# Order of weight splits, squares and a diagonal around two norms of a decoder layer

### What does this kernel compute?

```python
h = modulate(rms_norm(x, norm_ffn1[l]), mod[:, 0, 0], mod[:, 0, 1])
x = x + 0.5 * mod[:, 0, 2][:, None, :] * swiglu(h, w_ffn1_in[l], w_ffn1_out[l])
h = modulate(rms_norm(x, norm_mix[l]), mod[:, 1, 0], mod[:, 1, 1])
...
x = x + mod[:, 1, 2][:, None, :] * (merged @ w_out[l])
h = modulate(rms_norm(x, norm_ffn2[l]), mod[:, 2, 0], mod[:, 2, 1])
x = x + 0.5 * mod[:, 2, 2][:, None, :] * swiglu(h, w_ffn2_in[l], w_ffn2_out[l])
```

### What does the change do?

In the last round of FFN 1's down projection ScalarE makes the last weight split ahead of the square of tile 6 (the same order comes to FFN 2's last round, which has no squares). At the end of the mixer the first FFN 2 chunk is split in two parts of 1024 columns, and ScalarE does this ahead of square 5; VectorE subtracts part by part. Last, VectorE builds the diagonal of the first half of the second norm directly after its roots, and takes half tile (6, 1) behind it.

```diff
                 load_table(7, ACT.Sqrt)
-                for c in range(4):
-                    if c < 3:
-                        mix_split(21 + c)
-                    else:
-                        split(FIRST_CHUNK[1] // 2, 0, IN_ELEMS, (pe_used, FFN_USED[1] - 1))
+                def next_high():
+                    act.wait_ge(raw_in[0], 16 * (FIRST_CHUNK[1] // 2 + 1 - RAW_LATER[0]))
+                    act.wait_ge(pe_used, FFN_USED[1] - 1)
+                    n = IN_ELEMS // 2
+                    for part in range(2):
+                        nc.scalar.activation(w_hi[0][:, n * part:n * part + n], w_raw[0][:, n * part:n * part + n], ACT.Copy)\
+                            .then_inc(hi_done if part else half_hi_done, 1)
+                for c in range(3):
+                    mix_split(21 + c)
...
-                    if c == 3:
-                        break
                     for g in range(2):
                         m = 2 * c + g
+                        if m == 5:
+                            next_high()
                         act.wait_ge(out_evac, KD + m + 3)
                         square_x(m, SQUARES_BY_POOL[1] + m)
...
-                        if s % 2:
-                            m = 2 * i + s // 2
-                            act.wait_ge(out_evac, KD * 2 * f + m + 3)
-                            if f == 0:
-                                square_x(m, m)
+                        if last and s == 1:
+                            continue
+                        if s:
+                            m = 2 * i + s // 2 - (last and s == 2)
+                            if last or s % 2:
+                                act.wait_ge(out_evac, KD * 2 * f + m + 3)
+                                if f == 0:
+                                    square_x(m, m)
...
             def norm_ffn2():
+                n = IN_ELEMS // 2
+                for part in range(2):
+                    dve.wait_ge(hi_done if part else half_hi_done, FIRST_CHUNK[1] + 1 if part else 3)
+                    cols = slice(n * part, n * part + n)
+                    last = nc.vector.tensor_tensor(w_lo[0][:, cols], w_raw[0][:, cols], w_hi[0][:, cols].bitcast(F32),
+                                                   ALU.subtract)
+                last.then_inc(lo_done, 1)
                 gain_cols(2)
...
                 norm_var(2, 0)
-                norm_rsqrt(2, 0)
+                norm_diag(2, 0)
                 dve.wait_ge(tail_done, 4)
                 half_out(6, 1, 4, out_evac)
-                norm_diag(2, 0, False)
                 dve.wait_ge(rstd_wide, 3)
...
-                for c in range(4):
-                    if c < 3:
-                        mix_split(21 + c)
-                    else:
-                        split(FIRST_CHUNK[1], 0, IN_ELEMS)
+                for c in range(3):
+                    mix_split(21 + c)
```

More of the change, by code:

```diff
@@ L1331, in norm_rsqrt, with norm_diag @@
                 link(rsqrt_cols(2 * (l - 1) + hf + 2, slice(2 * hf, 2 * hf + 2)))
-            def norm_diag(l, hf, rsqrt=True):
+            def norm_diag(l, hf):
                 cols = slice(2 * hf, 2 * hf + 2)
-                if rsqrt:
-                    norm_rsqrt(l, hf)
+                norm_rsqrt(l, hf)
                 nc.vector.tensor_tensor(diag[:, hf, :].rearrange("p (t q) -> p t q", t=2),
```

### What does the profiler show before the change?

How to read it: one execution, slowest core, us unless ns; L and a number is a source line. 1 busy time by engine, 2 the same in 40 slices (tenths; PEclk the granted TensorE clock), 3 DMA queues, 4 the chain that set the end, 5 groups by cost and what they waited for, 6 DMA issues and landing times.

```text
span 1082.1 us, 13106 instructions
## 1 busy us (share of the span) xinstructions
PE 1050.4 (97%) x5086; PEld 885.0 (82%) x5086; DVE 530.6 (49%) x718; ACT 370.3 (34%) x519; POOL 70.1 (6%) x56
## 2 busy tenths in 40 slices
PE   3999999999999999998999999999999999999998
PEld 2888888888888899897888887898888888888887
DVE  5765555564663274677565455474333333322221
ACT  6633232323222144574444443334232323222211
POOL 0000000000000000851000004200000000000000
PEclk9999999999999999998999999999999999999999
DMA  9765555554763322121121122322323222222222
GB/s 353 285 243 191 193 194 189 199 184 168 246 235 123 117 87 101 71 89 68 40 78 41 76 78 78 117 79 78 114 80 112 81 105 88 91 82 83 104 87 98
DMA packets 28878, 138.62 MB, mean 128 GB/s; under 512 B 3248, under 2 KB 3504, under 8 KB 21168
## 3 DMA queue, kind: packets, MB, share of 16 engines
q1 hardware_dynamic: 28848, 138.23, 35.3%
HBM read 136.12 MB, written 2.10 MB: 128 GB/s over the span
## 4 chain that ended last, share of the span: by engine, by line
PE 87%; DVE 5%; POOL 3%; ACT 2%; issue 1%; DMA 1%; SPq 1%; DVEq 0%; POOLq 0%; ACTq 0%
PE bank L450 28%; PE bank L451 27%; PE bank L452 27%; PE bank L794 2%; DMA ada_first<-w_ada 1%; POOL window L1947 1%; ACT w_hi L894 1%; DVE w_lo L1290 1%; PE bank L810 1%; DVE qk_tok L1533 1%; POOL u_pad L1953 1%; PE bank L776 1%; POOL window L1952 1%; POOL h L1976 0%; DVE mvar L1639 0%
## 5 line engine op out<-in xcount | busy, mean ns | idle before, releaser
L450 PE MATMUL bank<-h_hi,w_hi 128*128 128x512 f32 (+1 forms) x976 | 373.6, 383 | 3.7 <-DVE h_lo L1480 2.8
L451 PE MATMUL bank<-h_hi,w_lo 128*128 128x512 f32 (+1 forms) x976 | 370.8, 380 | 0.0
L452 PE MATMUL bank<-h_lo,w_hi 128*128 128x512 f32 (+1 forms) x976 | 370.7, 380 | 0.0
L1290 DVE TENSOR_TENSOR w_lo<-w_raw,w_hi 128x2048 fp32r<-128x2048 f32 (+3 forms) x94 | 192.9, 2052 | 159.6 <-ACT w_hi L894 159.6
L450 PEld LDWEIGHTS bank<-h_hi,w_hi 128*128 128x128 f32 x976 | 184.3, 189 | 41.0 <-DVE h_lo L1480 3.2
L452 PEld LDWEIGHTS bank<-h_lo,w_hi 128*128 128x128 f32 x976 | 184.2, 189 | 34.8
L451 PEld LDWEIGHTS bank<-h_hi,w_lo 128*128 128x128 f32 x976 | 184.3, 189 | 33.7
L894 ACT ACTIVATE w_hi<-w_raw 128x2048 fp32r<-128x2048 f32 (+3 forms) x94 | 160.9, 1712 | 113.8 <-PE bank L452 63.5
L450 PE MATMUL bank<-act_hi,w_hi 128*128 128x512 f32 (+1 forms) x374 | 141.2, 378 | 0.5 <-DVE w_lo L1290 0.5
L452 PE MATMUL bank<-act_lo,w_hi 128*128 128x512 f32 (+1 forms) x374 | 140.8, 377 | 0.0
L451 PE MATMUL bank<-act_hi,w_lo 128*128 128x512 f32 (+1 forms) x374 | 140.8, 377 | 0.0
(11 more groups left out here) (189 smaller groups left out, 912.0 us busy)
## 6 DMA issues: line engine op xcount, KB each, us to landing
w_raw<-w_ffn_in SPq DMA_DIRECT2D x41, 1024.0 KB, 4.8
ada_raw<-w_ada SPq DMA_DIRECT2D x56, 512.0 KB, 5.1
w_raw<-w_ffn_out SPq DMA_DIRECT2D x32, 704.0 KB, 4.0
w_raw<-w_mix SPq DMA_DIRECT2D x19, 1024.0 KB, 4.8
ada_first<-w_ada SPq DMA_DIRECT2D x16, 512.0 KB, 12.7
w_raw<-w_ffn_in SPq DMA_DIRECT2D x6, 512.0 KB, 12.7
w_raw<-w_mix SPq DMA_DIRECT2D x3, 896.0 KB, 4.4
x_tok<-x_rows SPq DMA_DIRECT2D x4, 512.0 KB, 6.6
```

The costliest lines, as they stand in the source:

```text
L450: nc.tensor.matmul(dst, a_hi, b_hi, start=start, stop=False)
L451: nc.tensor.matmul(dst, a_lo, b_hi, start=False, stop=False)
L452: return nc.tensor.matmul(dst, a_hi, b_lo, start=False, stop=stop)
L1290: nc.vector.tensor_tensor(w_lo[slot][:, 0:size], w_raw[slot][:, 0:size], w_hi[slot][:, 0:size].bitcast(F32), ALU.subtract).then_inc(lo_don ...
```

### How fast was the old version?

| what | value |
|---|---|
| time, median of 3 (range) | 1082.01 us (1081.8 to 1082.19) |
| the profiled execution's own time | 1083.97 us |
| its span in the profile | 1082.1 us |
| granted clock of TensorE, mean | 0.995 |
| TensorE / VectorE / ScalarE / GpSimd busy | 97% / 49% / 34% / 6% |
| end of FFN 1: ScalarE starts square 6, then the last split | 371.76, 372.30 us |
| the same: VectorE takes down tile 6 (`x`), makes the last `w_lo` | 370.98, 373.69 us |
| end of the mixer: VectorE takes output tile 5; ScalarE squares it | 701.70, 702.49 us |
| the same: `w_lo` of the first FFN 2 chunk, start and duration | 704.96, 2.29 us |

### Faster or slower?

Change in run time: -0.18%.

The changed kernel took 1080.79 us (median of 16 runs, 1079.64 to 1083.19) against 1082.87 us for the kernel before in the same sessions (16 runs). The ratio is 0.9982, 95% interval 0.9975 to 0.9989: 1.95 us less, between 1.2 and 2.7 us. The forecast from 1082.0 us was 1079.9 us, 2.1 us less, in a range from 1079.1 to 1081.3 us.

A forecast was written before the change was run, and what follows sets the result against it. The prediction took TensorE, busy for 97% of the span, to bound the kernel almost everywhere. Its terms, 1.3 + 0.3 + 0.5 = 2.1 us off 1082.0, gave 1079.9 us, range 1079.1 to 1081.3.

The forecast's parts named there:

- first norm: weight split ahead of square 6: First norm: the split starts 1.3 us earlier (371.0 instead of 372.30), more than covering TensorE's 0.5 us wait.
- second norm: first FFN 2 chunk in two parts, ahead of square 5: Second norm: high half starts at 701.7, low half ends near 705.1, TensorE's sum begins near 709.0, 1.3 us earlier.
- second norm: diagonal ahead of the half tile: Second norm: the diagonal, no longer behind a half tile (0.48 us), is ready before TensorE reaches it, 0.3 us more.
- The split at the mixer's end: Ahead of the second norm: first half tile off the path, second ready about 707.4, 0.2 us of the wait left.
- the term of 1.3 us: Second norm: TensorE's sum of the squares begins near 709.0 instead of 710.33, cutting its 1.5 us wait.
- The two small waits: TensorE's 0.5 us wait for a low weight half (first norm) and 0.3 us for the diagonal (second norm) both go.
- TensorE's wait of 0.9 us for the last square of the first norm: First norm: this 0.9 us wait starts from TensorE's own half tile and stays.
- the moved squares would not delay a sum: Moved squares end on GpSimd near 705.6, before they are needed; delays outweighing the gain would give about 1083 us.

### Why was the prediction right?

The main cause of the 1.95 us (interval 1.2 to 2.7) is that TensorE waits less at the two norms: its waits of 0.5 us for a low weight half and of 0.3 us for the diagonal are gone, and its wait of 1.5 us for the summed squares is 0.5 us. Counted in the traces from a mark just ahead of each norm (VectorE takes down tile 6, or output tile 5) to a matmul of TensorE behind it, with each part of the change built alone, these are worth, in us:

| part | forecast | measured in the trace |
|---|---|---|
| first norm: weight split ahead of square 6 | 0.5 | 0.73 |
| second norm: first FFN 2 chunk in two parts, ahead of square 5 | 1.3 | 0.94 |
| second norm: diagonal ahead of the half tile | 0.3 | 0.53 |
| sum | 2.1 | 2.2 |

What bounds the kernel: the forecast said TensorE, so that only a shortened wait of TensorE counts and what is won there is carried to the end. That held. From the second spread of the second norm (723.56 us before, 719.73 after) to the end both kernels took 358.6 us.

The split at the mixer's end: the forecast had ScalarE start as output tile 5 is taken, the low half end 3.4 us later and the first half tile go off the path, with TensorE's sum of the squares 1.3 us earlier. The order was right and the two times were close: the high half starts 0.06 us after output tile 5 is taken, and the low half ends 3.51 us after it. The step that failed is the term of 1.3 us, which measured 0.94, and in it what stands between the low half and the half tile. VectorE's small gain operation took 1.26 us instead of 0.16, because GpSimd's add of square 5, moved by the same change, now falls on it. So the half tile was taken only 4.72 us after output tile 5, and the sum came 7.69 us after it (8.63 in the kernel before). With that add cut to 16 of its 512 columns the gain operation took 0.18 us, the half tile was taken at 3.65 us and the sum came at 7.36; with the gain operation moved ahead of the low parts the sum came at 7.35 us, 1.28 us earlier than in the kernel before. So the missing 0.35 us of the 1.3 are this collision. The forecast looked only at whether GpSimd's add would be done before it is needed (it put the end 3.9 us after output tile 5; it was 4.66), not at what the add holds up, nor at what holds up the add. The trace of the kernel before shows such collisions in the mixer, at 440 and at 486 us; their rows stand in the last section.

The two parts matter, and not only as an overlap of ScalarE and VectorE: with the chunk in one piece ahead of square 5 the sum came only 0.15 us earlier than before. The low half then ended 4.30 us after output tile 5 instead of 3.51; GpSimd's add lasted 2.80 us, until 1.15 us after it, and the gain operation ended with the add.

The two small waits: the forecast priced them at the idle time that the profile gives, 0.5 and 0.3 us, and both were too small. The order of FFN 1's last round alone brought 0.73 us; the diagonal's place alone 0.53 us, and 0.55 us on top of the split. Idle time is counted from the end of the last matmul, and a matmul of 256 columns is shown to end 0.28 us after its start while the next one in a running stream starts after 0.12 us. The starts around the 0.48 us wait were 0.76 and 0.23 us apart, 0.75 us more than two steps of the stream; those around the 0.28 us wait were 0.55 us apart (712.88 and 713.43), 0.43 us more than a step, and the matmul behind it took 0.48 us instead of 0.38.

TensorE's wait of 0.9 us for the last square of the first norm was said to stay, since it starts from TensorE's own half tile. It stayed at 0.9 us. That the moved squares would not delay a sum was right at the first norm, where GpSimd's add and the gain operation collide as well (2.21 and 1.26 us, against 1.29 and 0.16) but are done 3.7 us before the next half tile.

So the total came out right partly by luck, as two errors met: 0.35 us too much in one term, 0.45 us too little in the two others. The time was forecast at 1079.9 us, between 1079.1 and 1081.3; the median of 1080.79 us stands beside 1082.87 us for the kernel before in the same sessions, 0.9 us above the value that the forecast started from. From that value the same 2.1 us would have given 1080.8 us.

### What carries over to other kernels?

Price a wait of TensorE from the starts of the matmuls on both sides of it, against their spacing in the running stream, and not by the idle time of the row; for products of 256 columns the idle time left out a quarter of a microsecond of each wait here. When an operation of GpSimd is moved, look at what VectorE does in the same stretch: keep operations with two SBUF operands out of it, above all a small one that stands ahead of something on the path, and make small constants (here the gain) before the crowded stretch. The trace of the kernel as it is may show the price already: look for one shape of VectorE operation that takes longer wherever GpSimd runs.

### What did the runs show of the hardware?

GpSimd's adds and VectorE's operations on two SBUF operands ran one after the other. A 512-column add takes 1.29 to 1.30 us alone; beginning within `w_lo` it took 1.92 us (two parts of 1024 columns) and 2.80 us (one of 2048), each time ending 1.15 us after `w_lo`; an add of 16 columns took 0.93 us. In turn an operation of 8 columns behind `w_lo` took 1.26 us for 0.16. A VectorE operation with one tile in PSUM and one in SBUF kept its 0.48 us in the middle of such an add. The mixer of the kernel before has the same pattern, where GpSimd's add (POOL) again ends 1.15 us after `w_lo`:

```profile
440.23 2.29 DVE L1290 TENSOR_TENSOR w_lo<-w_raw,w_hi 128x2048 fp32r<-128x2048 f32 x1 [0.37 <-ACT w_hi L894]
440.67 3.00 POOL L1953 TENSOR_TENSOR u_pad<-window,u_pad 128x512 f32<-128x512 f32 x1
```

It also shows a VectorE operation with a single tile, in SBUF, that is longer beside GpSimd. On 32 columns it took 0.18 us alone; two of them took 2.82 us, and the first ended when GpSimd's operation did (488.91 us):

```profile
477.01 0.18 DVE L1536 TENSOR_SCALAR mvar<-mvar 128x32 f32<-128x32 f32 x1
486.21 2.82 DVE L1536 TENSOR_SCALAR mvar<-mvar 128x32 f32<-128x32 f32 x2
482.38 6.53 POOL L1960 TENSOR_TENSOR qk_tok<-qk_tok,mixc 128x2048 f32<-128x2048 f32 x1
```

The Trainium skill, "SBUF — State Buffer", section "SBUF: two separate sides", states it so: the shared port pair "is an exclusive lock, not a bandwidth split", taken for a whole instruction by a GpSimd operation, or by a VectorE operation in a two-port mode or with two SBUF inputs. The numbers above agree with one running after the other; the operation that is held is shown as longer and not as idle. Whether the operation on 32 columns ran in such a mode no view shows.

The profiled executions differ by more than the change is worth. Ahead of down tile 6, where the code is the same, the kernel before took 370.98 us and the changed one 369.81, with a granted clock of 1.00 in both up to 370 us; the reason is open. Between the norms TensorE's mean granted clock was lower in the first of these, 0.90 against 1.00 from 385 to 402 us; from 392 to 396 us it was 0.57 against 1.00, so most of that stretch ran at the lower level, 1.2 GHz. The stretch from 385 to 402 us (columns: window, us, busy us of each engine, clock, DMA share, GB/s; before, then changed):

```profile
385.00:402.00 17.00, 16.06 (x126) 15.86 (x125) 15.01 (x35) 8.37 (x17) 0.37 (x3) 0.90 0.36 130
```

```profile
385.00:402.00 17.00, 15.32 (x130) 14.76 (x129) 15.12 (x36) 7.45 (x15) 0.37 (x3) 1.00 0.36 130
```

The stretch from the first norm's sum to output tile 5 took 320.39 us in the one and 319.94 in the other. The run with the gain operation moved had 0.80 there and took 321.76 us. All three show the same wait of 0.9 us for the last square before it (up to 390.8, 388.9 and 390.0 us), so that wait alone does not make the clock fall; what does was not tried. The timed executions spread in the same way: of the changed kernel's 16, five with a mean granted clock of 0.997 took 1079.6 to 1080.1 us, eight with 0.995 took 1080.2 to 1081.2, and three with 0.994 took 1082.9 to 1083.2. The kernel before, timed beside the experiments, shows no such order (1082.3 to 1083.1 us at 0.997, 1081.5 to 1083.1 at 0.996), so the clock is not all of it.
